# A block scheme for the first part of the down projection

**Profiler page.** How to read it: one execution, slowest core, us unless ns; L and a number is a source line. 1 busy time by engine, 2 the same in 40 slices (tenths; PEclk the granted TensorE clock), 3 DMA queues, 4 the chain that set the end, 5 groups by cost and what they waited for, 6 DMA issues and landing times.

```text
span 1569.8 us, 25739 instructions; the slowest of 8 cores (1556.1 to 1569.8 us)
## 1 busy us (share of the span) xinstructions
PE 1524.3 (97%) x9390; PEld 869.2 (55%) x9390; DVE 891.1 (57%) x1536; ACT 312.1 (20%) x552; POOL 118.5 (8%) x156
## 2 busy tenths in 40 slices
PE   6999989999999999999999999999999999999997
PEld 2474544455555544444444444444444488888886
DVE  1672000068888877885776677667766611111177
ACT  2210001134444442233111221121112100000000
POOL 4100000000100010000000000000000100000000
PEclk9999999999999999999999999999999999999999
DMA  9999874737888292743766556555655698664433
GB/s 136 170 171 178 142 127 64 148 58 123 135 144 141 60 305 72 214 158 83 114 93 106 81 89 95 86 81 87 95 87 81 97 176 167 123 149 79 119 130 121
DMA packets 151845, 191.78 MB, mean 122 GB/s; under 512 B 54402, under 2 KB 98178, under 8 KB 150315
## 3 DMA queue, kind: packets, MB, share of 16 engines
q0 software_dynamic: 67456, 125.58, 50.3%
q1 hardware_dynamic: 81180, 59.84, 13.9%
q10 hardware_dynamic: 3087, 4.72, 1.6%
HBM read 281.30 MB, written 39.10 MB: 204 GB/s over the span
## 4 chain that ended last, share of the span: by engine, by line
PE 82%; DVE 6%; DMA 5%; issue 4%; ACT 2%; DVEq 0%; POOL 0%; ACTq 0%; SPq 0%; POOLq 0%
PE psf L737 32%; PE psf L775 20%; PE psf L438 13%; PE psf L515 9%; DMA kvs<-wkv 2%; PE psf L427 2%; DMA T<-tz 2%; PE psf L669 1%; PE psf L413 1%; DMA xTo<-xTo 1%; PE psf L418 1%; DVE xr L1333 1%; DMA ln1b<-ln1b 1%; DVE xr L1317 1%; PE psf L529 1%
## 5 line engine op out<-in xcount | busy, mean ns | idle before, releaser
L737 PE MATMUL psf<-x1T,gu 128*128 128x512 bf16 x656 | 148.3, 379 | 0.0
L737 PE MATMUL psf<-xs,gu 128*128 128x512 bf16 x656 | 148.3, 379 | 0.0
L737 PE MATMUL psf<-x1T,ws 128*128 128x512 bf16 x656 | 148.3, 379 | 0.0
L515 PE MATMUL psf<-xTh,wv 128*128 128x512 bf16 x512 | 125.8, 379 | 0.0
L515 PE MATMUL psf<-xTo,wv 128*128 128x512 bf16 x512 | 125.2, 379 | 0.0
L1455 DVE SCALAR_TENSOR_TENSOR Y<-Y,psf 128x256 f32<-128x256 f32 x48 | 20.2, 420 | 183.9 <-PE psf L775 166.6
L775 PE MATMUL psf<-wdB,hTa 128*128 128x256 bf16 x1024 | 117.0, 273 | 0.0
L438 PE MATMUL psf<-wv,xTh 128*128 128x512 bf16 x512 | 111.0, 379 | 0.0
L737 PEld LDWEIGHTS psf<-x1T,gu 128*128 128x128 bf16 x656 | 64.2, 98 | 77.4
L737 PEld LDWEIGHTS psf<-x1T,ws 128*128 128x128 bf16 x656 | 64.2, 98 | 77.4
L737 PEld LDWEIGHTS psf<-xs,gu 128*128 128x128 bf16 x656 | 64.2, 98 | 77.4
(11 more groups left out here) (210 smaller groups left out, 2203.5 us busy)
## 6 DMA issues: line engine op xcount, KB each, us to landing
gu<-wgu POOLq DMA_DIRECT2D x44, 1024.0 KB, 9.6
wdB<-wd POOLq DMA_DIRECT2D x12, 704.0 KB, 16.3
wdA<-wd POOLq DMA_DIRECT2D x12, 704.0 KB, 21.9
xTh<-xTh POOLq DMA_DIRECT2D x8, 1024.0 KB, 45.0
wv<-winqk POOLq DMA_DIRECT2D x8, 1024.0 KB, 8.9
wob<-wout POOLq DMA_DIRECT2D x4, 2048.0 KB, 21.6
woc<-wob POOLq DMA_DIRECT2D x8, 1024.0 KB, 11.9
xr<-xo SPq DMA_DIRECT2D x8, 768.0 KB, 5.2
```

Source lines behind the costliest of these rows:

```text
L515: ins = e.matmul(ps[:, :], lhsT=sl[:, k, c0:c0 + 128], rhs=rhs, start=(k == 0), stop=(k == 15))
L737: ins = e.matmul(ps[:, :], lhsT=w(k), rhs=x(k), start=start and k == 0, stop=stop and k == 7, skip_group_check=not start)
```

**Old kernel.**

| what | value |
|---|---|
| measured time, median of 3 runs | 1575.0 us (1573.05 to 1577.65) |
| profiled execution, span of its slowest core | 1569.8 us |
| spans of the eight cores | 1556.1 to 1569.8 us |
| TensorE busy | 1524.3 us, 97% |
| VectorE busy | 891.1 us, 57% |
| ScalarE busy | 312.1 us, 20% |
| chain that ended last, by engine | TensorE 82%, VectorE 6%, DMA 5% |
| casting DMA queue | 125.58 MB, 50.3% of the 16 engines' span |
| DMA queues without a cast, the largest | 59.84 MB, 13.9% |

**Computes.**

```python
h = layer_norm(ALPHA * x + mix)                        # (tokens, 2048), ALPHA = 2 ** 0.25
f = (silu(h @ w_gate) * (h @ w_up)) @ w_down           # 2048 -> 5632 -> 2048
out = layer_norm(ALPHA * h + f, ln2_g, ln2_b)
```

**Change tried.** The first 18 feature blocks' part of the down projection moves ahead of feature block 18. It runs as eight units, each of 512 tokens in four tiles (two in the lower half of the tokens, two in the upper) and 512 output columns, by the same 2x2 scheme: the block structure is over token halves and pairs of feature blocks and, for the weights, pairs of feature blocks and column halves. Its operand sums are made by VectorE, in `h_pair` for the activations and in `wa_P`, `wa_S` and `wa_D` for the weights. Each unit's result is added to the scaled rows of `x1d`, which are read and written back through one buffer, `aR`. The last 26 blocks' part runs as before with 26 matmuls for a tile, and adds to the rows without the scale.

```diff
+FA = 18
+PA = FA // 2
+FB = NF - FA
+NU = 8
...
-    hTa = A("hTa", [128, 32, 1024], BF16, 0)
-    hTb = A("hTb", [128, 12, 1024], BF16, 120 * K)
+    hT = A("hT", [128, FB, 1024], BF16, 0)
+    hS = A("hS", [128, PA, 1024], BF16, 36 * K)
+    hP = A("hP", [128, PA, 512], BF16, 54 * K)
+    wa = [A("wa0", [128, FA, 512], BF16, 120 * K), A("wa1", [128, FA, 512], BF16, 150 * K)]
+    waP = A("waP", [128, PA, 256], BF16, 138 * K)
+    waS = A("waS", [128, FA, 256], BF16, 196 * K)
+    aS1 = A("aS1", [128, 512], F32, 168 * K)
+    aS2 = A("aS2", [128, 512], F32, 170 * K)
+    aU = A("aU", [128, 512], F32, 205 * K)
+    aR = A("aR", [128, 4, 512], F32, 172 * K)
...
+                def down_product(ps, h, w, first, ks):
+                    for a in range(2):
+                        for k in ks:
+                            ins = e.matmul(ps[:, 256 * a:256 * a + 256], lhsT=h(a, k), rhs=w(k), start=first and k == 0 and a == 0,
+                                           stop=(k == PA - 1), skip_group_check=True)
+                    return ins
+
+                def down_unit(n):
+
+                    j, u = n // 2, n % 2
+                    W = wa[j % 2]
+                    b1, b2, b5, b6 = [begin((m, n)) for m in ("a1", "a2", "a5", "a6")]
+
+                    def tok(half, a):
+                        lo = 512 * half + 128 * (2 * u + a)
+                        return slice(lo, lo + 128)
+
+                    h1 = (b1, lambda a, k: hP[:, k, tok(0, a)], lambda k: waP[:, k, :])
+                    h2 = (b2, lambda a, k: hS[:, k, tok(1, a)], lambda k: W[:, 2 * k, 0:256])
+                    h5 = (b5, lambda a, k: hS[:, k, tok(0, a)], lambda k: W[:, 2 * k + 1, 256:512])
+                    h6 = (b6, lambda a, k: hT[:, 2 * k, tok(1, a)], lambda k: waS[:, 2 * k, :])
+                    if n == 0:
+                        e.wait_ge(wa_in[0], 48)
+                        e.wait_ge(waP_ready, 1)
+                        e.wait_ge(waS_ready, 1)
+                        e.wait_ge(hs_ready, PA - 1)
+                        for p in (h1, h2, h5, h6):
+                            down_product(*p, True, range(PA - 1))
+                        e.wait_ge(hs_ready, PA)
+                        last = range(PA - 1, PA)
+                        down_product(*h1, True, last).then_inc(m1_done, 1)
+                        down_product(*h2, True, last).then_inc(m2_done, 1)
+                        down_product(*h5, True, last).then_inc(m5_done, 1)
+                        down_product(*h6, True, last).then_inc(full[PS["a6", n][0]], 1)
+                    else:
+                        ks = range(PA)
+                        e.wait_ge(waP_ready, j + 1)
+                        down_product(*h1, True, ks).then_inc(m1_done, 1)
+                        e.wait_ge(wa_in[j % 2], 48 * (j // 2 + 1))
+                        down_product(*h2, True, ks).then_inc(m2_done, 1)
+                        down_product(*h5, True, ks).then_inc(m5_done, 1)
+                        e.wait_ge(waS_ready, j + 1)
+                        down_product(*h6, True, ks).then_inc(full[PS["a6", n][0]], 1)
+                    e.wait_ge(s1_ready, of_unit(n))
+                    down_product(b1, lambda a, k: hT[:, 2 * k + 1, tok(0, a)], lambda k: waS[:, 2 * k + 1, :], False,
+                                 range(PA)).then_inc(full[PS["a1", n][0]], 1)
+                    e.wait_ge(waD_ready, j + 1)
+                    e.wait_ge(s2_ready, of_unit(n))
+                    down_product(b2, lambda a, k: hT[:, 2 * k + 1, tok(1, a)], lambda k: W[:, 2 * k + 1, 0:256], False,
+                                 range(PA)).then_inc(full[PS["a2", n][0]], 1)
+                    e.wait_ge(t_ready, of_unit(n))
+                    down_product(b5, lambda a, k: hT[:, 2 * k, tok(0, a)], lambda k: W[:, 2 * k, 256:512], False,
+                                 range(PA)).then_inc(full[PS["a5", n][0]], 1)
+
                 for i, f in enumerate(range(NC, NF)):
+                    if f == FA:
+                        for n in range(NU):
+                            down_unit(n)
...
                 for c, t in DN_ORDER:
+                    if (c, t) == (0, 0):
+                        e.wait_ge(wd0_in, 32)
                     if t == 0 and 0 < c < 7:
-                        e.wait_ge(wd_in[c % 2], 64 * (c // 2 + (c % 2)))
+                        e.wait_ge(wd_in[c % 2], 32 * (c // 2 + (c % 2)))
                     ps = begin(("dn", c, t))
-                    for k in range(NF):
-                        if (c, t) == (0, 0) and k % 11 == 0:
-                            e.wait_ge(wd0_in[k // 11], 16)
-                        if c == 0 and t % 4 == 0 and k == NF - 1:
+                    for k in range(FB):
+                        if c == 0 and t % 4 == 0 and k == FB - 1:
                             e.wait_ge(h_done, 2 * (NF - NC) - 1 + t // 4)
-                        if (c, t) == (7, 0) and k % 11 == 0:
-                            e.wait_ge(wd7_in[k // 11], 16)
-                        ins = e.matmul(ps[:, 0:256], lhsT=hT_ap(k, slice(t * 128, (t + 1) * 128)), rhs=wd_of(c, k),
-                                       start=(k == 0), stop=(k == NF - 1))
+                        if (c, t) == (7, 0) and k % 13 == 0:
+                            e.wait_ge(wd7_in[k // 13], 16)
+                        ins = e.matmul(ps[:, 0:256], lhsT=hT_ap(FA + k, slice(t * 128, (t + 1) * 128)), rhs=wd_of(c, k),
+                                       start=(k == 0), stop=(k == FB - 1))
                     ins.then_inc(full[PS["dn", c, t][0]], 1)
...
+                def down_copies(n):
+
+                    if n == 0:
+                        e.wait_ge(h_done, 2 * (FA - NC))
+                    else:
+                        e.wait_ge(a_done, n)
+                    e.wait_ge(m1_done, of_unit(n))
+                    e.copy(out=aS1[:, :], in_=bank(("a1", n))[:, :]).then_inc(s1_ready, 1)
+                    e.wait_ge(m2_done, of_unit(n))
+                    e.copy(out=aS2[:, :], in_=bank(("a2", n))[:, :]).then_inc(s2_ready, 1)
+
                 for i, f in enumerate(range(NC, NF)):
+                    if f == FA:
+                        for n in range(NU):
+                            down_copies(n)
...
+                def h_pair(p, steps):
+
+                    f1, f2 = hT[:, 2 * p, :], hT[:, 2 * p + 1, :]
+                    if 2 * p + 1 < NC:
+                        for tb in range(2):
+                            wait_free(e, ("up", 2 * p, tb))
+                            wait_free(e, ("up", 2 * p + 1, tb))
+                    else:
+                        e.wait_ge(h_done, 2 * (2 * p + 2 - NC))
+                    e.tensor_tensor(out=hS[:, p, :], in0=f1, in1=f2, op=ALU.add)
+                    e.tensor_tensor(out=hP[:, p, :], in0=f1[:, 0:512], in1=f2[:, 512:1024], op=ALU.add).then_inc(dve_step, 1)
+                    steps += 1
+                    e.wait_ge(dve_step, steps)
+                    e.tensor_tensor(out=f1[:, 512:1024], in0=f1[:, 512:1024], in1=f1[:, 0:512], op=ALU.subtract)
+                    e.tensor_tensor(out=f2[:, 0:512], in0=f2[:, 0:512], in1=f2[:, 512:1024],
+                                    op=ALU.subtract).then_inc(hs_ready, 1)
+                    return steps
+
+                def wa_P(j):
+                    W = wa[j % 2]
+                    e.wait_ge(wa_in[j % 2], 48 * (j // 2 + 1))
+                    if j > 0:
+                        e.wait_ge(m1_done, of_unit(2 * j - 1))
+                    e.tensor_tensor(out=waP[:, :, :], in0=W[:, 0:FA:2, 0:256], in1=W[:, 1:FA:2, 256:512],
+                                    op=ALU.add).then_inc(waP_ready, 1)
+
+                def wa_S(j):
+                    W = wa[j % 2]
+                    e.wait_ge(wa_in[j % 2], 48 * (j // 2 + 1))
+                    if j > 0:
+                        wait_full(e, ("a1", 2 * j - 1))
+                    e.tensor_tensor(out=waS[:, :, :], in0=W[:, :, 0:256], in1=W[:, :, 256:512],
+                                    op=ALU.add).then_inc(waS_ready, 1)
+
+                def wa_D(j):
+                    W = wa[j % 2]
+                    e.wait_ge(waP_ready, j + 1)
+                    e.wait_ge(waS_ready, j + 1)
+                    e.tensor_tensor(out=W[:, 0:FA:2, 256:512], in0=W[:, 0:FA:2, 256:512], in1=W[:, 1:FA:2, 256:512],
+                                    op=ALU.subtract)
+                    e.tensor_tensor(out=W[:, 1:FA:2, 0:256], in0=W[:, 1:FA:2, 0:256], in1=W[:, 0:FA:2, 0:256],
+                                    op=ALU.subtract).then_inc(waD_ready, 1)
+
+                def down_sums(n, steps):
+
+                    j, u = n // 2, n % 2
+                    b1, b2, b5, b6 = [bank((m, n))[:, :] for m in ("a1", "a2", "a5", "a6")]
+                    S1, S2, U = aS1[:, :], aS2[:, :], aU[:, :]
+                    R = {(r, c): aR[:, 2 * r:2 * r + 2, 256 * c:256 * c + 256] for r in range(2) for c in range(2)}
```

(182 more changed lines are left out.)

**Predicted.** TensorE was taken to bound the feed-forward, with VectorE setting the pace at the end; 1575 - 16 + 23 + 29 + 10 = 1621 us, likeliest 1618 us, range 1590 to 1650 us.

**Outcome.** The kernel now needs 3.4% more time.

The changed kernel takes 1632.6 us (median), the kernel before 1575.3 us beside it: a ratio of 1.0343, 95% interval 1.0311 to 1.0374, slower by 57 us. One of its four executions took 1847.0 us, with one die at a mean granted clock of 0.83, and is left out of the ratio. The profiled execution's slowest core spans 1630.6 us, against 1569.8 us before. These are lines of its page: busy time by engine, and TensorE and its granted clock in 40 slices.

The account below looks back on a forecast made before the run.

Parts of the forecast that it names:

- TensorE's saving, 16 us: First 18 feature blocks of the down projection: 1008 matmuls for 1152 at 108.5 ns, saving TensorE 15.6 us.
- The end, 23 us lost: Last tiles: VectorE, needing 8.7 us per 128 tokens, sets the pace; end shrinks 2 to 3 us, not 25.4.
- The round trips, 29 us: Eight units: sums wait for store and load through `aR`; 20 us a unit while casting loads run, stalling 29 us.
- The size of one trip: Each unit's `aR` trip: 1 MB store 4.5 us, load 6, sums 4; under casting loads 1 MB had taken 22.3.
- The weight block held back, 10 us: Behind the units: next weight block loads only after the last store, holding block 20 and adding some 10 us.

**Why the prediction was right, and where it fell short.**

The change was forecast at 1618 us, 1590 to 1650, and took 1632.6 us (before: 1575.3 us). The outcome has two main causes. The eight units passed their rows through one buffer, so that each unit waited for a store of 1 MB and a load of 1 MB in turn; with the rows in three buffers, and every byte still moved, the kernel took 1591.0 us, 1.0134 of the kernel before instead of 1.0343, about 33 us less. On the slowest cores the units fell from 148.3 to 122.4 us and the blocks behind them from 322.2 to 314.3 us. And 23 us of the work moved forward could not be taken from the end, where VectorE's norms now set the pace; with the first 18 blocks' part simply left out of the kernel before, 100.5 us went of the 125.8 us that it costs TensorE, and the time from the last matmul to the end grew from 10.4 to 33.5 us.

**TensorE's saving, 16 us.** Right: 1152 matmuls for 1008, at 109.2 ns, are 15.7 us. The scheme does what it says, and this is all that it can bring here.

**The end, 23 us lost.** Right in mechanism and size. The forecast was that VectorE needs 8.7 us for 128 tokens beside 5.6 us of TensorE; its period became 8.59 us without idle time, and the time from the last matmul to the end grew from 10.4 to 33.7 us.

**The round trips, 29 us.** Right in mechanism; too small in size, and its match with a part of the loss is in part luck. The forecast was 20 us a unit while casting loads run, 15 us otherwise, and a stall of 29 us. The mean over all units came out at 20.2 us, but from 24.5, 22.5 and 20.8 us beside casting loads and 16.0 to 22.2 us without. TensorE's idle time in the stage was 27.8 us, yet the stage lost 38.3 us (148.3 us for 110.0 us of matmuls), since the estimate took every matmul at the full clock. After the five waits of 3.6 to 6.7 us the next 18 matmuls took 2.9 to 4.0 us instead of 2.13 us, and the granted clock in the windows of 20 us that hold them was 0.83 and 0.91, a mean of 2.4 GHz and 1.2 GHz. That is 9.4 us more, the term that the sum lacked. The Trainium skill, in "TensorE: Matmul & The Clock Gate", section "Part 1: The HAM clock gate", says that TensorE's clock is at half rate when it has been idle and that activity releases it; these rows agree, at 109.2 ns a matmul ahead of a wait and 205 to 222 ns right behind the four waits of 5.1 us and more.

**The size of one trip.** The estimate of 4.5 us for the store and 6 us for the load held for the stores beside which no casting load ran (4.3 to 5.5 us, one of 7.3 us), and was low for the loads, at 6.5 to 7.9 us. Beside a casting load of weights a store took 10.0 to 10.3 us, not the 22.3 us that the forecast had read for 1 MB in the kernel before. With the casting loads of two of the four weight groups cut to a sixth of their bytes the mean of the stage over the cores fell from 144.1 to 128.8 us. That the load has to stand behind the store's landing at all is a matter of the shared buffer. The Trainium skill says, in "DMA: Bandwidth & Descriptors", section "Two DMAs through the same engine are not ordered", that the order of two dependent transfers comes from waiting for the first one's completion; the chain agrees, for each load is issued after its store has landed (a store from 982.94 us lands at 993.21 us, its load is issued at 993.29 us), and this latency is paid seven times.

**The weight block held back, 10 us.** Right in mechanism and near in size, but one of two waits: blocks 18 to 43 took 7.9 us longer. TensorE first waited 3.0 us in block 18, as VectorE stood waiting for the last unit's rows until 1096.1 us, and the 8 matmuls behind that wait took 1.6 us longer; then it waited 1.8 us in block 19, as the weights of block 20, issued after the last store at 1106.0 us, came at 1114.9 us. With the rows in three buffers, by which both the rows and these weights come earlier, the blocks took what they took in the kernel before (314.3 us); what each of the two would cost alone was not tried.

**What was not in the sum.** The tiles of the down projection took 3.4 us more than their matmuls, 2.8 us of it in waits for weights that now have 22.7 us and not 38.4 us a column group to arrive (1.7 us for one group, 1.1 us for the last). And 3.8 us lie ahead of the units, 1.8 us of them ahead of block 3; their cause was not looked for.

**What stays open.** With three buffers the units still took 114 to 123 us for 110.0 us of matmuls. The waits there are for row loads and for one casting load, at a DMA share of 0.56 to 1.02 in windows of 20 us. And with the casting loads of two weight groups cut to a sixth, a single row load, issued together with three of these cut loads, still took 11.3 us on the core that set the time, and 10.2 us on one other core. Why was not found out.

**What to carry to other kernels.**

Saved matmuls shorten a kernel only where TensorE has the pace: before moving work forward from a tail in which another engine has 0.9 us to spare in 9.6 us, work out that engine's own time, since it is the floor for what is left. Partial results that go to DRAM and back through one buffer turn into a chain of store, load and sum for each piece; give them a second buffer, or keep the piece long against the round trip (the latter was not tried here). And behind each expected wait of TensorE of some microseconds, add what the matmuls lose at the lower clock: here 1.6 to 2.6 us behind each wait of 2.7 to 6.7 us, and nothing behind those of 1.8 us and less.

**What the runs showed of the hardware that was not expected.**

- Seven waits of TensorE, 27.8 us together, cost a further 9.4 us at the lower clock. The waits of 3.6 to 6.7 us were each followed by slow matmuls, the waits of 0.2 and 0.4 us were not. With three buffers, a wait of 1.5 us was followed by 18 matmuls at full speed, 2.12 us, and waits of 2.7 and 3.9 us by slow ones, 2.87 and 3.79 us.
- A casting load on another queue stretched a 1 MB store on the slowest core to 10.0 to 10.3 us, where the others took 4.3 to 5.5 us and one 7.3 us. The two 1 MB loads there that had a casting load issued 1.2 and 1.8 us behind them took 7.4 and 7.7 us, within the 6.5 to 7.9 us of the rest. That loads are hardly touched does not follow from this: with the casting loads cut, two row loads issued together with them took 10.2 and 11.3 us.
